# Identity products in front of TensorE's waits in the filter stage of a two-layer backbone

### What does this kernel compute?

```
h = sin(f0 * (z @ w1 + b1)); h = sin(f1 * (h @ w2 + b2))
h = (h @ w3).reshape(L, 2, ORDER, 512) * exp(-t * deltas)
h_full = concat([h_f, 0, reversed h_b[1:]])
h_full = h_full / (sum(|h_full|) + eps)
H = rfft(h_full)
...
out = (r0 * (y_hy @ w_hy_o) + r1 * (y_at @ w_at_o) + r2 * (y_pl @ w_pl_o)) @ w_out
return x + gate * out
```

### What does the change do?

A helper multiplies the 128 x 128 float32 identity with itself, into a bank that nobody reads, a given number of times. It is called in `hidden_to_taps` in front of the wait for taps (8 times for each wait of unit 0; 34, 16 and 8 times for the fourth, sixth and eighth of unit 1; 12 times for the eighth of units 2 and 3), 56 times in front of unit 0's first transposes, and 7 times in front of each later channel tile of them.

```diff
--- before.py
+++ after.py
@@ -126,6 +126,12 @@
                 last = pe.matmul(out, w[:, k, :], x[:, at(k), cols], start=(k == 0 and n == 0),
                                  stop=(k == kt - 1 and n == 2))
     return last
+
+
+def hold_clock(pe, bank, still, count):
+
+    for _ in range(count):
+        pe.matmul(bank[:, 0:P], still[:], still[:], start=True, stop=True)
 
 
 def chunks(ps):
@@ -475,6 +481,14 @@
                                      start=True, stop=True)
                 last.then_inc(S["pre"], 1)
 
+                def held(n, j):
+
+                    if n == 0:
+                        return 8
+                    if n == 1:
+                        return {3: 34, 5: 16, 7: 8}.get(j, 0)
+                    return 12 if j == 7 else 0
+
                 def hidden_to_taps(n, ct, d):
                     k = (n * CT + ct) * 2 + d
                     if d == 0 and ct == 0:
@@ -484,6 +498,7 @@
                         if n:
                             pe.wait_ge(S["hpo"], n)
                     if k:
+                        hold_clock(pe, ps[:, 5 if n else 0, :], ident, held(n, 2 * ct + d))
                         pe.wait_ge(S["taps"], k)
                     for i, x in enumerate(hid[n // 2]):
                         for c in range(3):
@@ -553,7 +568,10 @@
                 for ct in range(CT):
                     for d in range(2):
                         hidden_to_taps(0, ct, d)
+                hold_clock(pe, ps[:, 0, :], ident, 56)
                 for ct in range(CT):
+                    if ct:
+                        hold_clock(pe, ps[:, 0, :], ident, 7)
                     for f in (0, 2, 4):
                         turn(0, ct, f)
                 for n in range(NU):
```

### What does the profiler show before the change?

How to read it: one execution, slowest core, us unless ns; L and a number is a source line. 1 busy time by engine, 2 the same in 40 slices (tenths; PEclk the granted TensorE clock), 3 DMA queues, 4 the chain that set the end, 5 groups by cost and what they waited for, 6 DMA issues and landing times. The chain is left out here.

```text
span 3594.9 us, 47946 instructions
## 1 busy us (share of the span) xinstructions
PE 3275.3 (91%) x18198; PEld 3026.6 (84%) x18198; DVE 1840.1 (51%) x2355; ACT 1078.3 (30%) x1714; POOL 787.7 (22%) x393
## 2 busy tenths in 40 slices
PE   2588899999999999988999799999999999889999
PEld 1366699889889999966899797988989999867999
DVE  7767342444544674268552332544554762388451
ACT  2244342444444112122221332444442122122211
POOL 4233021121221111122122221122121111122223
PEclk6688999999999999999999899999999999999999
DMA  6465634424432443376544523443433433466534
GB/s 208 151 213 193 215 132 131 117 92 125 127 96 91 156 162 128 123 236 217 177 161 142 182 89 115 129 124 98 125 100 121 154 138 136 154 217 205 187 131 169
DMA packets 222805, 536.29 MB, mean 149 GB/s; under 512 B 37748, under 2 KB 95861, under 8 KB 221206
## 3 DMA queue, kind: packets, MB, share of 16 engines
q1 hardware_dynamic: 215670, 507.95, 42.3%
q10 hardware_dynamic: 6912, 25.17, 2.7%
HBM read 397.80 MB, written 162.28 MB: 156 GB/s over the span
## 5 line engine op out<-in xcount | busy, mean ns | idle before, releaser
L2156 PE MATMUL ps<-hh,w_high 128*128 128x384 f32 x1152 | 412.4, 358 | 11.5 <-ACT attn_fout L2335 4.4
L2156 PE MATMUL ps<-hh,w_low 128*128 128x384 f32 x1152 | 389.6, 338 | 0.0
L2156 PE MATMUL ps<-hl,w_high 128*128 128x384 f32 x1152 | 388.5, 337 | 0.0
L1377 PE MATMUL ps<-hh,w_high 128*128 128x384 f32 x1344 | 309.9, 338 | 7.2 <-PEq L116 7.2
L1377 PE MATMUL ps<-hl,w_high 128*128 128x384 f32 x1344 | 305.7, 335 | 0.0
L1377 PE MATMUL ps<-hh,w_low 128*128 128x384 f32 x1344 | 305.6, 334 | 0.0
L2500 DVE TENSOR_REDUCE attn_nmax<-ps 128x1 f32<-128x1280 f32 x144 | 194.2, 1353 | 147.7 <-PE ps L2200 147.7
L1377 PEld LDWEIGHTS ps<-hh,w_high 128*128 128x128 f32 x1344 | 239.4, 188 | 11.7 <-POOLq L1476 7.8
L2156 PEld LDWEIGHTS ps<-hh,w_high 128*128 128x128 f32 x1152 | 218.1, 189 | 33.4 <-issue 13.3
L1377 PEld LDWEIGHTS ps<-hl,w_high 128*128 128x128 f32 x1344 | 240.1, 188 | 0.0
L1377 PEld LDWEIGHTS ps<-hh,w_low 128*128 128x128 f32 x1344 | 239.8, 188 | 0.0
(11 more groups left out here) (301 smaller groups left out, 7250.6 us busy)
## 6 DMA issues: line engine op xcount, KB each, us to landing
tables<-in_dft_conv SPq DMA_DIRECT2D x64, 512.0 KB, 4.0
gates<-attn_fout SPq DMA_DIRECT2D x144, 192.0 KB, 2.7
branch_gate<-gates SPq DMA_DIRECT2D x48, 576.0 KB, 4.2
w_raw<-in_w_mg ACTq DMA_DIRECT2D x48, 512.0 KB, 4.0
mixin_grow<-in_w_ada SPq DMA_DIRECT2D x48, 512.0 KB, 3.6
conv_dh<-tables SPq DMA_DIRECT2D x96, 256.0 KB, 2.9
conv_dl<-tables SPq DMA_DIRECT2D x96, 256.0 KB, 3.5
aux<-qk SPq DMA_DIRECT2D x64, 288.0 KB, 6.1
```

Source lines behind the costliest of these rows:

```text
L1377: last = pe.matmul(dst, w[:, b, k, :], x[:, k, cols], start=(k == 0 and n == 0), stop=(k == KD - 1 and n == 2))
L2156: last = pe.matmul(ps[:, X_BANK, 0:CH], w[:, j % 2, k, :], x[:, k, (c % 3) * CH:(c % 3 + 1) * CH], start=(k == 0 and n == 0), stop=(k == K ...
```

### How long did it take before?

| what | value |
|---|---|
| time, median of 3 | 3599.34 us (3598.58 to 3604.18) |
| the profiled execution's own time | 3596.58 us |
| its span | 3594.9 us |
| mean granted TensorE clock | 0.955 |
| TensorE matmul busy | 3275.3 us (91%) |
| VectorE busy | 1840.1 us (51%) |
| ScalarE busy | 1078.3 us (30%) |
| GpSimd busy | 787.7 us (22%) |

### Faster or slower?

The kernel needs nearly the same time, 0.18% more.

The change made the kernel slower: 3607.57 us (median of 15 runs, 3603.91 to 3612.93) against 3601.53 us (3595.98 to 3605.97, 15 runs). The ratio is 1.0018, 95% interval 1.0010 to 1.0025: about 6.5 us lost where 9 were forecast to be won.

The account below looks back on a forecast made before the run. The prediction took TensorE to bound the kernel as a whole, but not the filter stage, where VectorE, ScalarE and DMA feed it in bursts. Gains of 11 us less 2 us made 9 us: 3590 us, range 3583 to 3599.

Parts of the forecast that it names:

- its way to the slow side: Filter stage: clock stays at half under the filler, fillers overrun by some 15 us, 3614 us in all; chance of slower 0.07.
- A filler product: Unit cost of the added matmuls in the filter stage: about 0.43 us each at half clock, 0.21 us at full.
- 11 us less 2: Filter stage: gains of 11 us together, less 2 us for holds that overrun or let the clock fall before 119 us.
- the taps of unit 0: Filter stage, 62 to 102.5 us: VectorE busy 38.75 of 40.5 us, so a faster TensorE gains nothing.
- The transposes: Filter stage, 119.2 to 141.3 us: VectorE's 0.89 us wait per channel tile shrinks about 0.7 us, by four tiles 3 us.
- The first spectrum block: Filter stage: 8.4 us at a clock of 0.59; a full clock gives about 3.4 us.
- The long wait of unit 1: Filter stage, 8.57 us wait filled by 34 products: the stretch behind it gives about 2 us.
- The 8.8 us from 187 us: Filter stage, clock 0.50: could give 4.4 us, but VectorE, busy 6.87 us, sets the next taps, so 1 us.
- the later dips: Filter stage, the other clock dips of units two and three: 2 us.

### Why was the prediction wrong?

**The main cause.** The change slowed the kernel because its 215 extra products moved TensorE's program, and with it the attention loop. 23 such products, put where TensorE was idle anyway and with nothing of the change, cost the same: ratio 1.0026 (1.0014 to 1.0037), against 1.0018 for the change. 23 were chosen because a product leaves four records in the trace, so that 860 and 92 instructions leave the same remainder over 256. The Trainium skill, "Runtime: NRT & Kernel Launch", section "Instruction fetch mechanics", gives 256 instructions to a 16 KiB block; the packets of the trace are of 16.4 KB. The whole change with 41 more, 1,024 instructions in all, took 3597.01 us against 3598.6 us for the kernel before, and the loop's fetches were back. Shifts by 0 and 1,024 instructions fetch, shifts by 92 and 860 don't; what other places do to a loop of this length no run shows. The mean granted clock is no guide to the loss: it was 0.964 in the profiled execution with the change and 0.955 without.

**How a better place loses time.** In its new place the loop's instructions need no fetching: packets of that queue fell from 164 to 113. TensorE no longer paused for 1.1 to 1.7 us at each turn of the loop, came sooner to the wait for VectorE's queries, and waited there 3.8 us in one piece instead of 1.9 to 2.5; the wait itself ended no sooner. Behind the undivided wait the granted clock was 0.53 to 0.72 over 6 us in three passes, where it had been 1.00, and the six products there took 2.47 us instead of 1.40. This befell all six passes behind a turn of the loop, before only one, and from one pass to the next it took 131.1 to 132.1 us, where the passes before at full clock took 129.2 to 129.7. A pause that was off the path had been splitting an idle stretch. With that wait filled by 14 products per pass and the loop in the new place, the kernel took 3600.17 us against 3602.69 for the kernel before (ratio 0.9984 to 1.0005): the clock's fall is what costs.

**The step that failed first: where the change acts.** The forecast summed the filter stage alone and took the rest of the program as unchanged. Of the 10.4 us between the two profiled spans, 8.1 arose in attention; 3.1 were there at its entrance, and the rest is what the stages between and behind gave and took. The forecast had no rival for it; its way to the slow side was fillers at half clock that overrun their waits, and that didn't happen: the 56 took 13.38 us inside 16.75, the 34 took 7.76 inside 8.57. A filler product cost 0.24 us (13.38 / 56), where the forecast said 0.21; its own row, nine products in 3.60 us at a clock of 0.60, gives 0.24 too.

**The second step that failed: a fuller clock gives its time back.** The forecast counted 11 us less 2. Term by term:
- That the taps of unit 0 gain nothing, because VectorE is the limit, held: VectorE was busy 38.50 of 40.5 us after, 38.75 before, while the clock rose from 0.50 to 0.84.
- The transposes were to give 3 us. VectorE's wait shrank by 0.12 us in the second channel tile, not 0.7, and from their first product to the first of the spectrum block they took 21.16 us instead of 22.13: 1.0 us. VectorE, with its folds in front, remained the limit.
- The first spectrum block was to give 3.4 us. It ran at 0.57 after 0.59, since the clock had fallen again near 138 us. In the variant with the 41 extra products it ran at 1.00 and was 3.2 us shorter (7.49 instead of 10.67 us from its first product to the third Fourier tile). The size was right, the holding was not sure; and it didn't reach the stage's end, since in that trace the lead was gone by 269 us.
- The long wait of unit 1 was to give 2 us behind it. TensorE's products were faster there, but the next wait moved from 4.57 to 3.53 us behind a filler of 3.74 us, and its product started at 188.27 us instead of 186.97: the taps came by way of a matrix load, not of TensorE. That load was issued at 179.02 us before and at 178.88 after, and ScalarE's cast of it started at 183.55 and 184.85; why it took longer stays open. Moving only the decay's loads one step back in the DMA queue's order cut the long wait from 8.57 to 2.22 us and the kernel from 3598.6 to 3578.18 us. The stage there was waiting for an order of loads, which the forecast named as "DMA" and didn't look into.
- The 8.8 us from 187 us were to give 1 us, the later dips 2 us. The clock in the former was 0.64 instead of 0.50, but they began 1.3 us late, as just said. No run separates the dips of units 2 and 3; at the stage's end nothing was won.

With the loop where it had been, the whole filler is worth 0 to 0.2% (ratio 0.9982 to 1.0000). How much of that is each filler stays open, as does what the lateness of 1.7 us at the stage's end means: kernels without the change's fillers in that stage ended it at 438.80, 440.68, 440.15 and 443.00 us in one trace each, those with them at 440.53 and 435.28.

### What carries over to other kernels?

Instructions added to an engine's program move every loop behind them: compare the instruction queue's packets and the pauses marked "issue" at a loop's turn before a difference is put down to the edited stage, and run the edit's length alone as a control. A pause that falls away off the path isn't a gain if it had divided an idle stretch; look at the granted clock behind the longer one. And before a faster clock is priced, follow the wait behind it through the DMA queue's order: here one load in front of another was worth 20 us, all the fillers together less than 7.

### What did the runs show of the hardware?

- A loop whose pass holds 1,556 products and weight loads of TensorE ran through the second and third passes without one instruction packet in one place, and with 19 packets in another. The Trainium skill, "Runtime: NRT & Kernel Launch", section "Instruction fetch mechanics", gives TensorE an instruction memory of 2,048 instructions, refilled in blocks of 256, a size that no run here measures. That a pass shorter than that may or may not need fetching, by its place, is what the runs show.
- The pause at the turn was 1.0 to 1.9 us where packets were fetched and 0.00 where not.
- A wait of 3.8 us left TensorE at 0.51 to 0.72 of its clock over the next 6 us in every pass looked at; the waits of 1.7 to 2.6 us, with some 5 us of work between them and the pause at the turn, mostly left it at full clock (six products in 1.40 us), but at half in four of 18 passes (2.37 to 2.47 us) of three kernels that fetched: the one before, that with the change and 41 products more, and that with the decay's loads later. What decides between the two stays open.
